# Delta-net: part of the second block solve is moved between the first duo's opening steps, and VectorE turns the second duo's blocks

**Profiler page.** One profiled execution on the slowest core, in us unless ns is written; L12 is line 12 of the kernel. 1 busy time (PEld: TensorE's weight loads), 2 busy tenths in 40 slices (PEclk: granted clock), 3 DMA queues, 4 the chain that ended last, 5 costly groups with the idle time before them and its releaser, 6 DMA issues. The chain is left out here.

```text
span 1854.9 us, 20297 instructions
## 1 busy us (share of the span) xinstructions
PE 1663.2 (90%) x7907; PEld 923.9 (50%) x7907; DVE 575.6 (31%) x1670; ACT 415.1 (22%) x1063; POOL 70.9 (4%) x61
## 2 busy tenths in 40 slices
PE   6897698999989898999989899998899869899996
PEld 5787674333337544333337433332688766433332
DVE  0576633111121523111123311111258563311113
ACT  1574132101012422110110201100367412211111
POOL 1001100000000000000000000000001100000000
PEclk9998899999999999999999999999999889999998
DMA  8703159999996237999998699998660235899995
GB/s 215 205 18 85 32 205 342 371 393 397 392 383 234 109 114 298 393 398 393 392 355 309 219 365 393 398 393 299 171 172 27 74 103 203 322 393 397 394 392 198
DMA packets 276571, 507.62 MB, mean 274 GB/s; under 512 B 29785, under 2 KB 98761, under 8 KB 276474
## 3 DMA queue, kind: packets, MB, share of 16 engines
q1 hardware_dynamic: 271258, 487.41, 72.7%
q0 software_dynamic: 5216, 18.88, 2.6%
HBM read 495.73 MB, written 10.52 MB: 273 GB/s over the span
## 5 line engine op out<-in xcount | busy, mean ns | idle before, releaser
L614 PE MATMUL bank<-WGU,SC 128*64 128x512 f32 x1536 | 339.2, 594 | 2.7 <-ACT SC L666 2.7
L614 PEld LDWEIGHTS bank<-WGU,SC 128*64 128x64 f32 x1536 | 107.6, 137 | 211.0 <-issue 207.5
L648 PE MATMUL bank<-WD,SC 128*64 128x512 f32 x640 | 148.7, 597 | 17.3 <-ACT SC L675 12.4
L722 DVE COPY XT<-bank 64x512 f32<-64x512 f32 x128 | 88.1, 688 | 227.8 <-PE bank L648 226.9
L671 ACT ACTIVATE SC<-bank 128x256 f32<-128x256 f32 x64 | 24.5, 383 | 472.7 <-PE bank L614 472.7
L614 PE MATMUL bank<-M,SC 128*64 128x512 f32 x512 | 120.7, 624 | 8.8 <-DMA M<-moe_w_up 8.8
L659 PE MATMUL bank<-XT,SC 128*128 128x512 f32 x256 | 117.9, 603 | 5.9 <-DVE XT L722 5.9
L716 DVE TENSOR_TENSOR SC<-SC,bank 128x256 f32<-128x256 f32 x64 | 26.6, 416 | 279.2 <-ACT SC L671 279.2
L1538 PE MATMUL bank<-XT,WGU 128*128 128x256 f32 x384 | 91.8, 398 | 11.7 <-ACT WGU L1930 11.7
L1538 PE MATMUL bank<-XT,M 128*128 128x256 f32 x384 | 89.5, 393 | 13.7 <-PEq L154 10.1
L648 PE MATMUL bank<-M,SC 128*64 128x512 f32 x384 | 89.7, 598 | 9.3 <-ACT SC L675 9.3
(11 more groups left out here) (251 smaller groups left out, 2042.0 us busy)
## 6 DMA issues: line engine op xcount, KB each, us to landing
WGU<-moe_w_gate SPq DMA_DIRECT2D x96, 1024.0 KB, 14.5
WGU<-moe_w_up SPq DMA_DIRECT2D x96, 1024.0 KB, 14.3
WD<-moe_w_down SPq DMA_DIRECT2D x40, 2048.0 KB, 16.8
M<-moe_w_down SPq DMA_DIRECT2D x24, 2048.0 KB, 18.7
M<-moe_w_gate SPq DMA_DIRECT2D x32, 1024.0 KB, 15.9
M<-moe_w_up SPq DMA_DIRECT2D x32, 1024.0 KB, 15.4
M<-a_w_in SPq DMA_DIRECT2D x24, 512.0 KB, 6.1
WGU<-a_w_in SPq DMA_DIRECT2D x24, 512.0 KB, 6.6
```

The source lines that it names most:

```text
L614: last = k.nc.tensor.matmul(k.bank[6][64 * c:64 * c + 64, :], self.T["XG"][:, kk, 64 * b:64 * b + 64], weights[:, kk, :, 256 * c:256 * c + ...
L648: last = k.nc.tensor.matmul(k.bank[7][64 * c:64 * c + 64, :], self.T["HT"][:, f % 2, f // 2, :], weights[:, f, 512 * c:512 * c + 512], sta ...
L722: last = self.k.nc.vector.tensor_copy(self.T["Y"][64 * b:64 * b + 64, 512 * c:512 * c + 512], self.k.bank[7][64 * c:64 * c + 64, :])
```

**Starting point.**

| | before |
|---|---|
| median of 3 executions | 1861.0 us |
| the profiled execution, its own time | 1857.06 us |
| its span in the trace | 1854.9 us |
| PE busy | 1663.2 us, 90% |
| DVE busy | 575.6 us, 31% |
| mean granted TensorE clock | 0.964 |
| layer 0, first matmul of phase_c(1): start, PE idle before it | 229.13 us, 15.03 us |
| layer 3, the same | 1519.35 us, 15.08 us |
| layer 0, a transpose of 32 blocks on POOL (L1686) | 2.87 to 2.92 us |

**Task.**

```python
def _chunk_gated_delta(q, k, v, g, beta):
    ...
    gamma = jnp.exp(jnp.where(incl, G[..., :, None] - G[..., None, :], -jnp.inf))
    kk = jnp.einsum("bhntd,bhnsd->bhnts", k, k)
    m = jnp.where(strict, kk * gamma, 0.0) * beta[..., :, None]
    tri = m + jnp.eye(c, dtype=F32)
    rhs = jnp.concatenate([v * beta[..., None], k * (beta * jnp.exp(G))[..., None]], axis=-1)
    sol = lax.linalg.triangular_solve(tri, rhs, left_side=True, lower=True, unit_diagonal=True)
    ...
def gated_deltanet_mixer(x, w_in, conv_w, a_log, dt_bias, norm_w, w_out):
    ...
    o_fwd = _chunk_gated_delta(q, k, v, decay[:, :, 0], beta[:, :, 0])
    o_bwd = flip(_chunk_gated_delta(flip(q), flip(k), flip(v), flip(decay[:, :, 1]), flip(beta[:, :, 1])))
    ...
```

**Change tried.** VectorE's list of the second solve is begun in phase_c(0) with its first entry (the wait for the blocks) ahead of the first `keep`, and with 20, 10 and 8 operations behind the first, second and third, where none stood before; the later places keep their counts, and what is left is issued at the end of phase_c(0) as before. For the second duo both transposes of blocks move from GpSimd to VectorE: the one ahead of the solve becomes part of the list's first entry, the one behind the solve part of its last. The first duo's stay on GpSimd.

```diff
         @block.gpsimd
         def _(pool):
...
             turn("out", 0)
-            turn("in", 1)
             wait(pool, "s_done", 2)
             nc.gpsimd.memset(T["Y"][1], 0.0).then_inc(s["y_zero"].h, 1)
-            wait(pool, "y_zero", 2)
-            turn("out", 1)
...
                 def begin():
                     wait(dve, "blocks_in", 64 * (d + 1))
+                    if d == 1:
+                        nc.vector.tensor_tensor(T["LB"][96:128, :].rearrange("p (i j) -> p i j", i=BLK),
+                                                T["BLK"][96:128, :].rearrange("p (i j) -> p j i", i=BLK),
+                                                kept(slice(96, 128), 1), ALU.mult).then_inc(s["turned_in"].h, 1)
                     wait(dve, "turned_in", d + 1)
                 ops.append(begin)
...
                     nc.vector.memset(bass.AP(a.tensor, a.offset, [list(a.ap[0]), [BLK + 1, BLK]]), 1.0).then_inc(s["solved"].h, 1)
+                    if d == 1:
+                        wait(dve, "solved", 2)
+                        nc.vector.tensor_tensor(T["BLK"][64:96, :].rearrange("p (i j) -> p i j", i=BLK),
+                                                T["LB"][64:96, :].rearrange("p (i j) -> p j i", i=BLK),
+                                                kept(slice(64, 96), -1), ALU.mult).then_inc(s["blocks_turned"].h, 1)
...
             def phase_c(d):
                 wait(dve, "y_zero", d + 1)
-                for step in range(NB - 1):
+                ahead(solving, 1)
+                for step, room in enumerate((20, 10, 8)):
                     keep(d, False, step)
+                    ahead(solving, room)
                 decay_first(d, 0)
                 decay_first(d, 1)
                 keep(d, False, 3)
```

More of the change, by code:

```diff
@@ L1666, in _, with kept @@
                 load_down(k, sp, layer, 2 + b, third_buffers(k)[1][b], k.sem(f"third_wd_loaded{b}"))
+        def kept(part, towards):
+            a = T["steps"][part, BLK - 1:BLK]
+            return bass.AP(a.tensor, a.offset, [list(a.ap[0]), [towards, BLK], [-towards, BLK]])
         @block.gpsimd
         def _(pool):
-            def kept(part, towards):
-                a = T["steps"][part, BLK - 1:BLK]
-                return bass.AP(a.tensor, a.offset, [list(a.ap[0]), [towards, BLK], [-towards, BLK]])
             def turn(which, d):
```

**After the run.** Faster: a run takes 0.65% less time than it did.

| | before | changed |
|---|---|---|
| median, first comparison (5 executions each) | 1857.9 us | 1847.91 us (1841.21 to 1850.06) |
| ratio, 95% interval | | 0.9935 [0.9916, 0.9954] |
| median, second comparison (26 and 10 executions) | 1858.75 us | 1843.96 us (1836.72 to 1853.9) |
| ratio, 95% interval | | 0.9924 [0.9904, 0.9945] |
| profiled execution: its time, its span | 1857.06, 1854.9 us | 1845.9, 1844.1 us |

By the ratios the kernel became faster by 12 us in the first comparison (0.0065 x 1857.9) and by 14 us in the second (0.0076 x 1858.75); the medians themselves are 10.0 and 14.8 us apart. The work of TensorE is unchanged, VectorE has 8 us more; what went is idle time.

The account below looks back on a forecast made before the run. TensorE idles about 15 us per layer until the second duo's inverses return, bound by when VectorE's solve begins. Per layer, 6.0 plus 1.7 less 1.0 gives 6.7 us, twice 13.4: 1848 us, range 1842 to 1855.

Parts of the forecast that it names:

- VectorE is packed up to the end of the solve: Second duo's solve in each layer: 38 operations moved into VectorE's earlier waits end the solve about 6.0 us earlier.
- 1.0 us taken off: Each layer: longer operations at later places delay VectorE's copies and TensorE's steps; VectorE then waits for last outputs, costing 1.0 us.
- The last transpose saves 1.7 us for each layer: Behind the second solve: moving the transpose from GpSimd to VectorE saves 2.87 + 0.15 - 1.3 = 1.7 us per layer.
- The first transpose is free: Ahead of VectorE's first copy at 180.84: the transpose fits into 7.68 us of waiting, with its data already there.
- Nothing is given back later: Behind the stage: large loads move with it, and following experts keep TensorE and DMA engines busy, so no gain is lost.
- The other side: In phase_c(0): strided transpose as slow as GpSimd's and copies late by 3 us or more per half would give about 1865 us.

**Why the prediction was right, and two of its terms were not.**

The main cause is shown: VectorE's block solve of the second duo set when TensorE could go on, and 38 of its operations, 6.1 us of work, now stand in time in which VectorE used to wait. A stage here is the time from the first matmul of the first duo's phase_c to the first of the second duo's; there is one in layer 0 and one in layer 3. The two together took 104.5 us before and 89.2 to 89.7 us in three traces of the changed kernel, and TensorE's idle time at their end fell from 15 to between 6.5 and 7 us. With those operations moved early and nothing else changed, the kernel took 0.9930 of its time before [0.9914, 0.9947]; with the transposes moved to VectorE and nothing else, 1.0011 [0.9999, 1.0023]; with 20 early instead of 38, 0.9949 [0.9926, 0.9972], and a time from one solve's last memset to the next one's that shrank by 3.4 us instead of 6.3. The whole change gives 0.9935 [0.9916, 0.9954] and, measured again, 0.9924 [0.9904, 0.9945]. The forecast was 1848 us in a range of 1842 to 1855; the medians were 1847.91 and 1843.96 us. That the first median meets the forecast to 0.1 us is luck: the forecast took 13.4 us off a median of 1861.0 us from three executions, and with more executions the kernel before stood at 1857.9 and 1858.75 us. What was forecast is the difference, 13.4 us, against 12 and 14 us by the ratios.

Step by step:

- *VectorE is packed up to the end of the solve, so the end moves with the work that is taken out: about 6.0 us for each layer.* It held: 6.11 us in layer 0 between the same two instructions. With only the early operations added, the end of the solve came 6.1 us sooner after the first matmul of phase_c(0) (37.4 us on the mean of two traces, 43.5 before), and with the whole change 6.6 us sooner (36.9 us on the mean of three traces).
- *1.0 us taken off, because longer operations at the later places hold up the copies and so TensorE, and VectorE then waits for the last outputs.* This term was wrong. TensorE did wait 1.20 us for a copy, where no such wait stood before, but VectorE stayed packed through it (0.17 us of idle time in the last copies) and it, not TensorE, paced the rest of phase_c(0). TensorE still had 6.84 us to wait at the end, so its delay cost nothing here.
- *The last transpose saves 1.7 us for each layer, with 1.2 us estimated for it on VectorE.* Its size was off: a transpose takes 1.88 to 1.98 us on VectorE, 1.92 in the first trace, and the second write of the inverses is issued 1.07 us sooner, not 1.7. The estimate was taken from a pass of 1024 contiguous elements (1.23 us), but the transpose reads with a step of 32 elements, 128 bytes. The Trainium skill, in "SBUF — State Buffer", section "Door 1: The DMA port swizzle", says that an access which crosses to another 16-byte line pays a penalty. 1.92 against 1.23 us agrees with that, but the two passes differ in their partitions (32 against 128) and second operands too, and no run here changed the step alone, so this cause is argued and not shown.
- *The first transpose is free, in VectorE's wait of 7.68 us ahead of its first copy of a block row, and its data are there.* It came out nearly free, with less room than that: the blocks came back from device memory only 5.55 us into the wait. In layer 0 of the first trace the transpose ran from 177.81 to 179.73, and the copy came at 180.21. In three of the six places in the traces of the changed kernel the copy followed the transpose with no wait between, so it may have been late by some tenths. With the list begun in its old place, behind the fourth copy, the transpose is not free: with both transposes on VectorE and nothing moved early, the end of the solve came 0.85 and 1.45 us later after the first matmul of phase_c(0) than in the kernel before.
- *Nothing is given back later, since the large loads follow the stage.* This is open to within 2.6 to 4.1 us. In three traces of the changed kernel the two stages are 14.9, 15.3 and 14.8 us shorter, where the sum said 13.4, but the rest of the span is longer than in the one trace of the kernel before: 1754.6, 1753.6 and 1753.0 against 1750.4 us. In the first two TensorE waits some 5 us, instead of 1.9, at the branch behind layer 1's expert stage; in the third it waits 1.9 us there, and 2.6 us are lost in layer 1's attention at a lower granted clock (0.89 against 0.94). The wait at the branch was long in one trace and short in another both for the changed kernel and for the one with the early operations alone, so it isn't a fixed cost of the change. Whether the change makes it more frequent no run shows.
- *The other side, a strided transpose as slow as GpSimd's and copies late by 3 us or more.* Neither occurred: 1.92 against 2.87 us, and 1.20 us of waiting.

So two of the terms missed, by +1.0 and by -0.6 us for each layer, and mostly cancelled in the sum. That they cancelled is luck too.

What the transposes add on top of the early operations is open as far as the time goes: the ratios 0.9924 (both parts) and 0.9930 (early operations alone) have overlapping intervals. The traces put it at some 3 us for both layers (stages of 89.2 to 89.7 us with them, 92.3 and 93.1 without). Some 1.1 us of it for each layer is the second write that is issued sooner. The other 0.5 us is what the end of the solve gains from the first matmul of phase_c(0) on (36.9 against 37.4 us); it would fit the first copy, which no longer waits for GpSimd's transpose, but no run isolates that.

**What to carry to other kernels.**

When a side task on one engine ends after the main work and blocks it, look at where that engine waits while the task is already ready to run: here each microsecond of the task put there brought its end forward by the same amount (6.10 us moved, 6.11 us gained). Count what the pieces cost where they'll stand, and let the copies that the other engine needs be late, if that engine isn't the one that ends last. A helper operation that moves to the engine that ends last costs its time wherever that engine is packed; here one fell into idle time, and the other stood at the end of the chain, where 1.92 us on VectorE replaced 2.87 us on GpSimd and a hand-over. A strided pass is not to be costed from a contiguous one (1.92 against 1.23 us).

**What the runs showed of the hardware.**

The wait of TensorE's sequencer at the branch that ends an expert stage is 1.88 to 5.21 us at one and the same place of the program, from execution to execution. It is the branch behind the expert stage of layer 1. Eight traces gave 1.90, 1.90, 1.89 and 1.88 us, or 5.17, 4.98, 4.77 and 5.21, and nothing between. At the branch one layer earlier it was 2.00 to 2.04 us in all eight, at the one a layer later 4.80 to 5.22 us in all eight. The long wait costs more than its length, because TensorE comes out of it slower: its next 12 matmuls took 5.39 us after a short wait and 6.79 to 8.27 us after a long one. The mean granted clock over them was 1.00 in the kernel before (958.10 to 963.50), after the short wait, and 0.65 in the first trace of the changed kernel (953.90 to 962.10), after the long one. The Trainium skill, in "Runtime: NRT & Kernel Launch", section "Instruction fetch mechanics", says that a taken branch whose target is not in the window already fetched makes the engine wait for a fetch by DMA. Waits of two sizes at one branch would fit that; no run here isolates it. It matters for reading small differences: up to 6 us of a span, 0.3%, can come from this one place (3.3 us of waiting and up to 2.9 us in the matmuls behind it).

The shorter idle time did not bring the clock back. The windows that hold the first 16 matmuls of the second duo, layer 0, in the kernel before and in the changed one (busy time of PE, PEld, DVE, ACT and POOL with the count of instructions, granted clock, DMA share, GB/s):

```profile
229.10:232.70 3.60, 3.57 (x16) 3.57 (x17) 0.00 (x0) 0.57 (x1) 0.00 (x0) 0.50 0.90 322
```

```profile
221.70:225.30 3.60, 3.59 (x17) 3.59 (x18) 0.00 (x0) 0.57 (x1) 0.00 (x0) 0.50 0.98 389
```

The granted clock is 0.50 in both, the lower of the two levels (1.2 GHz), after 15.03 us of idle time and after 6.84. The 16 matmuls take 3.78 and 3.79 us, where the same line's next 16 take 1.95 us in both kernels. So the gain in the stage is waiting time and not clock; TensorE's busy time in the whole program is 1663.2 and 1663.3 us.
